# Depthwise convolution of an encoder layer: two of eight channel blocks computed on VectorE instead of TensorE

**Trace summary.** How to read it: one execution, slowest core, us unless ns; L and a number is a source line. 1 busy time by engine, 2 the same in 40 slices (tenths; PEclk the granted TensorE clock), 3 DMA queues, 4 the chain that set the end, 5 groups by cost and what they waited for, 6 DMA issues and landing times.

```text
span 553.8 us, 10035 instructions; the slowest of 8 cores (551.6 to 553.8 us)
## 1 busy us (share of the span) xinstructions
PE 531.3 (96%) x4118; PEld 487.0 (88%) x4118; DVE 270.8 (49%) x561; ACT 203.4 (37%) x401; POOL 127.7 (23%) x149
## 2 busy tenths in 40 slices
PE   6989998999999999999999999999999999999994
PEld 5889886888888798999999999989998998888894
DVE  3674976666666514200000000037443549999874
ACT  5534564334333221200000100016444429988740
POOL 1693321808333522212211000022000133000000
PEclk7998999999999999999999999999999999999998
DMA  7894112103000079998888888856553768999901
GB/s 223 301 283 144 68 43 72 39 2 115 0 2 1 1 201 333 341 344 267 247 241 243 247 241 253 240 153 187 157 156 110 228 198 228 331 344 339 307 4 38
DMA packets 28268, 100.67 MB, mean 182 GB/s; under 512 B 3392, under 2 KB 3648, under 8 KB 28224
## 3 DMA queue, kind: packets, MB, share of 16 engines
q1 hardware_dynamic: 27360, 98.71, 57.3%
q0 software_dynamic: 288, 1.05, 0.7%
q10 hardware_dynamic: 576, 0.28, 0.2%
HBM read 99.50 MB, written 0.52 MB: 181 GB/s over the span
## 4 chain that ended last, share of the span: by engine, by line
PE 83%; DVE 8%; ACT 2%; POOL 2%; issue 2%; DMA 1%; DVEq 0%; ACTq 0%
PE bank L892 22%; PE st_ps L874 11%; PE st_ps L658 6%; PE bank L765 4%; PE bank L764 4%; PE bank L763 4%; PE bank L459 3%; PE bank L696 3%; PE bank L461 3%; PE bank L460 3%; PE st_ps L916 2%; PE bank L632 2%; PE bank L675 2%; PE bank L789 2%; POOL low L1739 2%
## 5 line engine op out<-in xcount | busy, mean ns | idle before, releaser
L892 PE MATMUL bank<-act,raw 128*128 128x158 f32 x896 | 122.7, 298 | 0.2
L892 PEld LDWEIGHTS bank<-act,raw 128*128 128x128 f32 x896 | 121.2, 189 | 1.0 <-issue 0.8
L1331 DVE TENSOR_TENSOR low<-raw,high_ring 128x1024 fp32r<-128x1024 f32 x62 | 71.5, 1213 | 2.0 <-ACT high_ring L1044 1.9
L1044 ACT CAST high_ring<-raw 128x1024 fp32r<-128x1024 f32 x62 | 60.2, 1062 | 0.0
L1464 DVE TENSOR_REDUCE tile_max<-bank 128x1 f32<-128x512 f32 (+1 forms) x64 | 43.0, 683 | 20.2 <-PE bank L632 18.5
L874 PE MATMUL st_ps<-hid,raw 128*128 128x158 f32 x352 | 47.4, 297 | 0.0
L874 PEld LDWEIGHTS st_ps<-hid,raw 128*128 128x128 f32 x352 | 47.3, 190 | 0.0
L1577 DVE TENSOR_TENSOR hid<-bank,gate_s 128x158 f32<-128x158 f32 x21 | 6.8, 322 | 81.7 <-PE bank L892 81.7
L658 PE MATMUL st_ps<-qs_f,k_f 98*128 98x158 f32 x256 | 40.7, 300 | 1.4 <-ACT qs_f L1149 0.6
L658 PEld LDWEIGHTS st_ps<-qs_f,k_f 98*128 98x128 f32 x256 | 37.5, 190 | 4.8 <-ACT p_f L1160 2.6
L1225 ACT ACTIVATE gate_s<-bank 128x158 f32<-128x158 f32 x21 | 6.4, 303 | 80.4 <-PE bank L892 80.4
(11 more groups left out here) (245 smaller groups left out, 1025.2 us busy)
## 6 DMA issues: line engine op xcount, KB each, us to landing
raw<-chunks SPq DMA_DIRECT2D x164, 512.0 KB, 5.6
raw<-xt SPq DMA_DIRECT2D x8, 512.0 KB, 15.3
uq_f<-uq SPq DMA_DIRECT2D x8, 384.0 KB, 8.9
raw<-ukv SPq DMA_DIRECT2D x4, 512.0 KB, 12.1
wq_f<-wq SPq DMA_DIRECT2D x2, 768.0 KB, 13.7
wkv_f<-wkv SPq DMA_DIRECT2D x2, 576.0 KB, 8.0
gb<-rows_in POOLq DMA_DIRECT2D x2, 512.0 KB, 5.6
out_rows<-res SPq DMA_DIRECT2D x2, 256.0 KB, 2.5
```

What stands on the lines that cost most here:

```text
L892: ins = mm(wide_bank(g, part)[:, wide], weights[:, tok[k]], (act_1, act_2)[n][:, k, :], start=k == 0, stop=k == NK - 1)
L1044: ins = copy(h, r)
L1331: ins = tt(l, r, h, sub)
```

**Old kernel.**

| what | value |
|---|---|
| runs, us | 555.22, 573.33, 577.17 |
| the profiled execution, us | 555.8 |
| its span on the slowest core, us | 553.8 (all cores 551.6 to 553.8) |
| granted TensorE clock, mean of the core | 0.988 to 0.994 of full speed |
| TensorE busy | 531.3 us (96%), 83% of the chain that ended last |
| VectorE busy | 270.8 us (49%), 8% of that chain |
| ScalarE busy | 203.4 us (37%), 2% of that chain |
| GpSimd busy | 127.7 us (23%), 2% of that chain |
| convolution products (L916) | x512, 382.1 to 424.5 us |

**Task.**

```python
def conformer_conv_mixer(x, w_in, b_in, dw, dw_b, ln_g, ln_b, w_out, b_out):
    D = x.shape[-1]                                  # 1024 channels
    h = x @ w_in + b_in
    h = h[..., :D] * jax.nn.sigmoid(h[..., D:])      # gated product ("glu")
    h = lax.conv_general_dilated(                    # depthwise, 31 taps
        h, dw[:, None, :].astype(h.dtype), window_strides=(1,),
        padding=[(CONV_PAD, CONV_PAD)],
        dimension_numbers=('NWC', 'WIO', 'NWC'),
        feature_group_count=D) + dw_b
    h = layer_norm(h, ln_g, ln_b)
    h = jax.nn.silu(h)
    return h @ w_out + b_out
```

**Change tried.** Blocks 0 and 1 are no longer convolved on TensorE, and their strips are no longer copied. Their `glu` goes to a buffer of its own, `glu_first`, and VectorE computes each as 31 steps over 128x128: the first multiplies by the weight of tap 0 and adds the bias, each later one multiplies a shifted window of 128 tokens by its weight and adds it to `conv`. Each step waits for the one before of its block. Nine steps of block 0 stand behind its gated product; the others stand in alternation (five of block 1, four of block 0) behind the strip copies of each following block. On TensorE `convolve` and `block_mean` start with block 2, and the means of blocks 0 and 1 stand behind the last convolution. The taps of these two blocks lie one to a column, and GpSimd makes `taps` for six blocks.

```diff
+DVE_CONV, HEAD_TAPS = 2, 9
...
-        [root_wide] = region(186, ("root_wide", [P, WIN], F32))
+        root_wide, glu_first = region(186, ("root_wide", [P, WIN], F32), ("glu_first", [P, DVE_CONV, WIN], F32))
...
             def block_mean(b):
-                pe.wait_ge(block_out, b + 1)
-                return mm(MEAN[:, 0:OWN], ones[:], conv[:, b, :], start=b == 0, stop=b == NK - 1)
+                if b < DVE_CONV:
+                    pe.wait_ge(tapped[b], TAPS)
+                else:
+                    pe.wait_ge(block_out, b - DVE_CONV + 1)
+                return mm(MEAN[:, 0:OWN], ones[:], conv[:, b, :], start=b == DVE_CONV, stop=b == NK - 1)
 
             wide_tiles(1, IN_CHUNK + 2, IN_WIDE + 1, True)
-            wide_tiles(1, IN_CHUNK + 4, IN_WIDE + 2, False, (0,))
-            convolve(0)
-            wide_tiles(1, IN_CHUNK + 4, IN_WIDE + 2, False, (1,))
-            convolve(1)
-            block_mean(0)
-            for b in range(3, NK):
+            for b in range(2, NK):
                 wide_tiles(1, IN_CHUNK + 2 * b, IN_WIDE + b, False)
-                convolve(b - 1)
-                if b >= 2:
+                if b > DVE_CONV:
+                    convolve(b - 1)
+                if b > DVE_CONV + 1:
                     block_mean(b - 2)
             convolve(NK - 1)
             block_mean(NK - 2)
+            for b in range(DVE_CONV):
+                block_mean(b)
             block_mean(NK - 1).then_inc(mean_ps, 1)
...
+            def tap(b, t):
+
+                dst, weight = conv[:, b, :], C_DW + STEPS * P // STRIP * b + t
+                if t == 0:
+                    v.wait_ge(glu_done, b + 1)
+                    V.tensor_scalar(dst, glu_first[:, b, 0:OWN], cols[:, weight:weight + 1], cols[:, C_DWB + b:C_DWB + b + 1],
+                                    ALU.mult, ALU.add).then_inc(tapped[b], 1)
+                else:
+                    v.wait_ge(tapped[b], t)
+                    stt(out=dst, in0=glu_first[:, b, t:t + OWN], scalar=cols[:, weight:weight + 1], in1=dst,
+                        op0=ALU.mult, op1=ALU.add).then_inc(tapped[b], 1)
+
+            def taps_of_both(step):
+
+                for t in range(5):
+                    tap(1, 5 * step + t)
+                    if t < 4 and HEAD_TAPS + 4 * step + t < TAPS:
+                        tap(0, HEAD_TAPS + 4 * step + t)
+                if step == 5:
+                    tap(1, TAPS - 1)
...
+                if b >= DVE_CONV:
+                    v.wait_ge(glu_done, b + 1)
+                    if b >= DVE_CONV + 2:
+                        v.wait_ge(block_ps, b - DVE_CONV - 1)
+                    for r, c in STRIPS[0:10]:
+                        n = min(REACH, WIN - c)
+                        ins = V.tensor_copy(shifted[STRIP * c:STRIP * (c + 1), b % 2, r, 0:n],
+                                            glu_of(b)[STRIP * r:STRIP * (r + 1), c:c + n])
+                    ins.then_inc(shift_dve, 1)
+                if b == 0:
+                    for t in range(HEAD_TAPS):
+                        tap(0, t)
+                elif b < NK - 1:
+                    taps_of_both(b - 1)
```

More of the change, by code:

```diff
@@ L275, in trunk @@
             "gate_done", "hid_done", "turn_ps", "hid_hi_done", "hid_lo_done"))
+        tapped = [sem(f"tapped{b}") for b in range(DVE_CONV)]
         masked, glu_done, taps_made, edge_done, shift_dve, shift_act, block_ps, block_out = (sem(n) for n in (
@@ L385, in wide_bank, with glu_of @@
             return bank[2 * (g % 2) + part]
+        def glu_of(b):
+            return glu_first[:, b, :] if b < DVE_CONV else glu[:, b % 2, :]
         IN_WIDE = NF
@@ L905, in convolve @@
             def convolve(b):
[L906 to L909, removed]
+                n = b - DVE_CONV
+                pe.wait_ge(shift_dve, n + 1)
+                pe.wait_ge(shift_act, n + 1)
+                if n == 0:
+                    pe.wait_ge(taps_made, NK - DVE_CONV)
                     pe.wait_ge(edge_done, 1)
-                if b >= 3:
-                    pe.wait_ge(block_out, b - 2)
+                if n >= 3:
+                    pe.wait_ge(block_out, n - 2)
                 for i in range(STEPS):
@@ L1232, in block_outputs @@
             def block_outputs(b):
-                act.wait_ge(block_ps, b + 1)
+                act.wait_ge(block_ps, b - DVE_CONV + 1)
                 activate(conv[:, b, :], block_bank[b % 3][:, 0:OWN], ACT.Identity, bias=cols[:, C_DWB + b:C_DWB + b + 1]
@@ L1238, in shifts @@
                 act.wait_ge(glu_done, b + 1)
-                if b >= 2:
-                    act.wait_ge(block_ps, b - 1)
+                if b >= DVE_CONV + 2:
+                    act.wait_ge(block_ps, b - DVE_CONV - 1)
                 for r, c in STRIPS[10:]:
                     n = min(REACH, WIN - c)
-                    ins = copy(shifted[STRIP * c:STRIP * (c + 1), b % 2, r, 0:n], glu[STRIP * r:STRIP * (r + 1), b % 2, c:c + n])
+                    ins = copy(shifted[STRIP * c:STRIP * (c + 1), b % 2, r, 0:n],
+                               glu_of(b)[STRIP * r:STRIP * (r + 1), c:c + n])
                 ins.then_inc(shift_act, 1)
@@ L1256, in _ @@
                              bias=cols[:, C_BIN + NK + b:C_BIN + NK + b + 1]).then_inc(wide_gate, 1)
-                shifts(b)
-                if b:
+                if b >= DVE_CONV:
+                    shifts(b)
+                if b > DVE_CONV:
                     block_outputs(b - 1)
@@ L1588, in _ @@
             tt(early_bias[:, 1:2], bank[1][:, WIN:WIN + 1], cols[:, C_BIN:C_BIN + 1], ALU.add).then_inc(early_ps, 1)
-            tt(glu[:, 0, :], bank[1][:, wide], root_wide[:], ALU.mult).then_inc(early_ps, 1)
+            tt(glu_of(0), bank[1][:, wide], root_wide[:], ALU.mult).then_inc(early_ps, 1)
+            def tap(b, t):
[15 more added lines that the diff above has]
+                    tap(1, TAPS - 1)
             v.wait_ge(mask_in, 16)
@@ L1598, in _ @@
                     v.wait_ge(early_ps, 5)
-                    stt(out=glu[:, 0, :], in0=glu[:, 0, :], scalar=early_bias[:, 1:2], in1=gate_s[:, 0, :],
+                    stt(out=glu_of(0), in0=glu_of(0), scalar=early_bias[:, 1:2], in1=gate_s[:, 0, :],
                         op0=ALU.add, op1=ALU.mult).then_inc(glu_done, 1)
@@ L1602, in _ @@
                     wait_used(v, IN_CHUNK + 2 * b + 1)
-                    if b >= 2:
-                        v.wait_ge(shift_act, b - 1)
-                    stt(out=glu[:, b % 2, :], in0=wide_bank(IN_WIDE + b, 1)[:, wide], scalar=cols[:, C_BIN + b:C_BIN + b + 1],
+                    if b >= DVE_CONV + 2:
+                        v.wait_ge(shift_act, b - DVE_CONV - 1)
+                    stt(out=glu_of(b), in0=wide_bank(IN_WIDE + b, 1)[:, wide], scalar=cols[:, C_BIN + b:C_BIN + b + 1],
                         in1=gate_s[:, b % 2, :], op0=ALU.add, op1=ALU.mult).then_inc(glu_done, 1)
[L1607 to L1616, removed]
+                if b >= DVE_CONV:
+                    v.wait_ge(glu_done, b + 1)
+                    if b >= DVE_CONV + 2:
+                        v.wait_ge(block_ps, b - DVE_CONV - 1)
+                    for r, c in STRIPS[0:10]:
+                        n = min(REACH, WIN - c)
+                        ins = V.tensor_copy(shifted[STRIP * c:STRIP * (c + 1), b % 2, r, 0:n],
+                                            glu_of(b)[STRIP * r:STRIP * (r + 1), c:c + n])
+                    ins.then_inc(shift_dve, 1)
[4 more added lines that the diff above has]
+                    taps_of_both(b - 1)
+            v.wait_ge(block_out, NK - DVE_CONV)
+            for b in range(DVE_CONV):
+                v.wait_ge(tapped[b], TAPS)
             centre(2, conv)
@@ L1811, in _ @@
             pool.wait_ge(pool_steps, 1 + HEADS + P // STRIP)
-            for b in range(NK):
+            for b in range(DVE_CONV, NK):
                 pool.wait_ge(wide_hid, 2 * b + 2)
@@ L1829, in _ @@
             roots(R_NORM + 2, OWN)
-            pool.wait_ge(block_ps, NK)
+            pool.wait_ge(block_ps, NK - DVE_CONV)
             for i in range(2):
@@ L1860, in layout @@
     dw = np.concatenate([a["conv_dw"][0], np.zeros((STEPS * SHIFTS - TAPS, D), np.float32)])
+    own = dw[:, :DVE_CONV * P].reshape(-1, DVE_CONV, P).transpose(2, 1, 0).reshape(P, -1)
     dw = dw.reshape(STEPS, SHIFTS, NK, P // STRIP, STRIP).transpose(1, 4, 2, 0, 3).reshape(P, -1)
+    dw = np.concatenate([own, dw[:, own.shape[1]:]], axis=1)
     parts = [vector(a["mla_q_norm"][0]), vector(a["mla_kv_norm"][0]), dw,
```

**Outcome.** The edit saved 0.82% of the run time.

The ratio of the time after to the time before is 0.9918, 95% interval 0.9889 to 0.9948: the kernel became faster by 0.8%, about 4.6 us of 557. The shortest run took 551.85 us, against 555.22 us before; the medians of all 18 runs of each kernel are 571.86 us after and 576.21 us before.

The account below looks back on a forecast made before the run. TensorE was taken to set the pace at 6.61 us per block. Gains of 3.8 and 0.84 us, less some 0.6 us for late means, were stated as -4.3 us: from 555.5 to 551.3 us, range 549.5 to 555.5.

Parts of the forecast that it names:

- the base: Whole kernel: the time before the change, taken as 555.5 us, from which the forecast gain was subtracted.
- The gain: Convolution layer: forecast sum of -4.3 us, with later stages, bound by TensorE, shifting by all of it.
- Two convolutions of 1.88 us off the path: TensorE in the convolution layer: two convolutions taken off, 2 x 1.88 = 3.8 us of the path that sets the end.
- The two means leave the stream, 0.84 us: TensorE in the convolution layer: two channel means leave the stream ahead of the last convolution, 0.84 us.
- the last convolution ends: TensorE at the last block: the last convolution was to end about 5 us earlier, from 3.8 and 0.84.
- the wait for the last copies: TensorE ahead of the last convolution: last strip copies out about 0.6 us late, against a 0.7 us wait before.
- The two means behind the last convolution give back 0.6 us: After the last convolution: the two means stand there, partly hidden under ScalarE's output, so some 0.6 us comes back.
- VectorE stays off the path: Convolution layer, per block: VectorE has 3.2 + 2.6 = 5.8 us of work against TensorE's 6.61.
- Alternating steps: VectorE after the first nine steps: the two blocks alternate, about 0.28 us apart, nine steps in about 2.6 us.
- dependent ones: VectorE, first nine steps of block 0: each waits for the one before, 0.37 us each, 3.3 us in all.
- The way in which the change could have been slower: VectorE: steps of 0.45 us make 7.2 us per block and a 560 us kernel; no chance of its own given.

**Why the direction and size came out as forecast, and the stated time did not.**

**What happened.** The kernel became 0.8% faster (ratio 0.9918, interval 0.9889 to 0.9948) because two of eight convolutions left TensorE, the engine that sets the pace. The stretch from the first wide product of the convolution layer to the squares of the layer norm fell from 52.31 to 47.83 us, and the 126 us behind it stayed as they were. With 64 products of the same shape put back on TensorE, and the copies and the 62 VectorE steps as in the changed kernel, the stretch was 52.00 us again: 4.17 of the 4.48 us are those products and TensorE's return from them to the wide ones. With 60 of the 62 steps left out it was 47.84 us: the work that VectorE took on cost nothing.

**The stated time missed.** The prediction was 551.3 us, range 549.5 to 555.5; the median of all runs is 571.86 us. The step that failed is the base. It set out from 555.5 us, near the shortest run and the profiled execution, and gave no reason for leaving out the other two of the three times on hand, 573.33 and 577.17; over 18 runs the median before is 576.21. The five shortest of the 18 runs of the changed kernel, 551.85 to 553.57 us, lie in the range and the other 13 lie above it. The gain, forecast at 4.3 us, is 4.48 us in the stretch. The stated sum does not come out of its own terms, though: 3.8 + 0.84 - 0.6 is 4.04 us, and 555.5 - 4.3 is 551.2.

**Two convolutions of 1.88 us off the path: right.** With the return to the wide products, 0.19 us each, they are worth 4.16 us, a little more than the 3.8 that were counted. That return was in no term.

**The two means leave the stream, 0.84 us: too large.** The chain gives 0.42 us to a channel mean, but its own work is only 0.22 us: each of three further means in a row took that. What is left, 0.2 us, is the return from the narrow weights of the convolution to weights of 128 columns, which the first product behind a convolution pays, whichever it is: 32 wide entries took 4.31 us behind a mean and 4.50 behind a convolution. So the two means are worth 0.45 us. In all the last convolution ends 4.61 us earlier. The prediction said about 5: its terms add up to 4.64, and the wait for the last copies, put at 0.7 us before and 0.6 after, did not shrink (0.70 us before, 0.69 after).

**The two means behind the last convolution give back 0.6 us: wrong in size.** They cost 0.10 us: with the two moved ahead of the last convolution the stretch fell only from 47.84 to 47.74. Behind the last convolution ScalarE reads the block out and loads its table, 1.9 us before it can begin the squares, and the means run beside that; they only push back the subtraction of the mean, and with it the second half of the squares. The returns that were left out and the means that were counted too high cancel, 0.39 us each. The cost at the end, put almost 0.5 us too high, leaves the terms as written at 4.04 us, so that the stated 4.3 lies as near the measured 4.48 as it does is partly luck.

**VectorE stays off the path: right, and with numbers close to the measured ones.** It was put at 5.8 us of work per block against TensorE's 6.61; it took 5.60. Alternating steps start 0.26 us apart (forecast 0.28, from the time of eight steps divided by eight, which counts the tail of the last one too), dependent ones 0.39 (forecast 0.37). The way in which the change could have been slower, VectorE's period longer than TensorE's, is real: with the steps made twice it was 8.09 us, VectorE became the path, and the run took 567.97 us.

The Trainium skill, "VectorE: DVE Perf Modes", section "Two Vector instructions with no wait between them", says that a held instruction, one whose operands start in another quadrant of partitions than those of the last, starts only when all earlier ones have finished. The trace agrees on both sides: the strip copies, which move from quadrant to quadrant, follow one another at 0.245 us, not under their own 0.23 us, while the steps, all on the same partitions, start 0.26 us apart though each lasts 0.35, even with a semaphore wait between them that is already met.

**What to carry to other kernels.**

Where one engine sets the pace for a whole stretch, work may go to an engine with idle time until its period per block reaches the pace: here 1.0 us of 6.61 was still free with the steps in, and 2.5 us more of them per block made VectorE the path. Put chains whose steps depend on each other in alternation, with a second chain between them: a step then costs its start distance, 0.26 us, and not its duration with the wait, 0.39. And read the base of a prediction from all the measured times, not from the execution that happens to be profiled.

**What the runs showed of the hardware.**

- TensorE's return from products with 32 columns of weights to those with 128 costs 0.19 us, and the first full product pays it: 32 wide entries take 4.50 us behind a convolution and 4.31 behind a mean, and that mean takes 0.42 us where further ones in a row take 0.22.
- A wait can cost more than its length. In the kernel with the steps made twice TensorE stood idle for 5.94 us ahead of the last convolution. The granted clock was 1.00 before, 0.72 over the idle stretch and 0.54 in the convolution, near the lower of the two levels (1.2 of 2.4 GHz), and 64 entries took 3.53 us that take 1.95 elsewhere. Behind the convolution it was 1.00 again. Waits of 1.4 to 2.1 us in the blocks before had not brought it down. The Trainium skill, "TensorE: Matmul & The Clock Gate", section "What's actually happening", has the array's clock throttled by default and released by activity; the trace agrees, with the fall over the idle stretch and 1.00 after it.
- The depthwise convolution is cheap on TensorE, which is why so little was to be gained: 64 entries in 1.88 us are 29 ns each, against 114 ns for entries with 128 columns of weights and the same 128 columns of data (128 of the output product in 14.54 us). The Trainium skill, "TensorEngine Tiling (Array Packing)", section "When to Use Tiling", gives fourfold column tiling for weights with 32 columns. A quarter of 114 ns is 28, and the trace agrees.
